# Sample attention in four groups: the next group's scores formed inside the present group's chain

## The edit

The scores of the next group (compressed, window, new window tokens) go onto TensorE's queue between the past values and the turning of the selected weights of the present group. VectorE takes the next group's compressed softmax and past mask between the mask of the selected scores and the mix. The page scores follow the importance product in every group but the first. The turn of the mix goes behind the page scores of the next group, and ScalarE, no longer VectorE, lays it out. Turned tiles use banks 6 and 1 in place of 6 and 0; the small products of banks 1 and 5 move to banks 5 and 4; the columns of maxima and sums alternate between two pairs.

```diff
-S_TURN = (6, 0)
+S_TURN = (6, 1)
...
+            def first_scores(gi):
                 b2 = gi % 3
...
-                if gi:
-                    pe.wait_ge(s_ms, gi)
-                for bb, g, rows, feat, q, at in pairs():
+                if gi:
+                    pe.wait_ge(s_masked, 2 * gi - 1)
+                for bb, g, rows, feat, q, at in pairs(gi):
+                    pe.matmul(PS[rows, 5, 64:64 + SS], q, kv("kw")[feat, at:at + SS], start=True, stop=True)
+                for bb, g, rows, feat, q, at in pairs(gi):
                     mm = pe.matmul(PS[rows, 5, 0:NB], q, KCT[feat, NB * (1 + 2 * gi + bb):NB * (2 + 2 * gi + bb)],
                                    start=True, stop=True)
                 mm.then_inc(s_cmp, 1)
                 pe.wait_ge(sp_loaded[b2], (2 + PAGES) * 16 * (gi // 3 + 1))
                 pe.wait_ge(pool_loaded[b2], PAGES * 16 * (gi // 3 + 1))
...
+                for bb, g, rows, feat, q, at in pairs(gi):
+                    mm = pe.matmul(PS[rows, 0, :], q, KWS[b2][feat, bb, :], start=True, stop=True)
                 mm.then_inc(s_win, 1)
+
+            def page_scores(gi):
...
+            def turn_out(gi):
+                pe.wait_ge(s_mixed, gi + 1)
+                turned_tiles(OC[:, 0, 0, :], [(0, HD)])
...
+            first_scores(0)
+            page_scores(0)
+            for gi in range(4):
+                b2 = gi % 3
+                if gi:
+                    pe.wait_ge(s_masked, 2 * gi)
...
                 pe.wait_ge(s_pc, gi + 1)
...
                 turned_tiles(ST, [(64, 64 + NB)])
-                pe.wait_ge(s_turned, turn)
...
+                if gi:
+                    page_scores(gi)
+                    turn_out(gi - 1)
+                pe.wait_ge(s_turned, turn_base(gi) + 1)
+                if gi:
+                    pe.wait_ge(s_mixed, gi)
...
                 mm.then_inc(s_pv, 1)
+                if gi < 3:
+                    first_scores(gi + 1)
                 pe.wait_ge(s_exp, 2 * gi + 2)
                 turned_tiles(PB[:, 1, :], [(k * P, k * P + P) for k in range(4)])
...
-                pe.wait_ge(s_mixed, gi + 1)
-                pe.transpose(PS[0:HD, 5, 128:256], OC[:, 0, 0, :], ident).then_inc(s_outT, 1)
+            turn_out(3)
...
+            cmp_exp(0)
+            branch_exp(0, 0)
+            for gi in range(4):
+                if gi:
+                    act.wait_ge(s_pv, 3 * gi)
+                move([(PTB[0:NB, 0, 0:P], NB, P)])
+                if gi:
+                    lay_out(gi - 1)
+                act.wait_ge(s_pv, 3 * gi + 1)
+                move([(PTB[:, 0, 0:4 * P], P, 4 * P)])
+                move([(PTB[0:SS, 0, 4 * P:5 * P], SS, P)])
+                branch_exp(gi, 1)
+                if gi < 3:
+                    cmp_exp(gi + 1)
+                act.wait_ge(s_pv, 3 * gi + 2)
+                move([(PTB[:, 0, 0:4 * P], P, 4 * P)])
+                move([(PTB[:, 1, 0:4 * P], P, 4 * P)])
+                move([(PTB[0:SS, 0, 4 * P:5 * P], SS, P)])
+                if gi < 3:
+                    branch_exp(gi + 1, 0)
+            lay_out(3)
...
+            cmp_and_past(0)
+            for gi in range(4):
+                chosen(gi)
+                if gi < 3:
+                    cmp_and_past(gi + 1)
+                mixed(gi)
```

More of the change, by code:

```diff
@@ L322, in build @@
         s_turn, s_turned = sem("s_turn"), sem("s_turned")
-        s_pv, s_mixed, s_outT, s_ms = sem("s_pv"), sem("s_mixed"), sem("s_outT"), sem("s_ms")
+        s_pv, s_mixed, s_ms = sem("s_pv"), sem("s_mixed"), sem("s_ms")
         ms_hi = sem("ms_hi")
@@ L437, in build, with turn_base @@
         N_TURNS = len(TURNS) + 2
+        def turn_base(gi):
+            return 7 * gi - 1 if gi else 0
         def page_numbers(eng, lo, hi):
@@ L792, in _, with pairs @@
             turn = 0
-            for gi in range(4):
-                b2 = gi % 3
[L796 to L802, removed]
+            def pairs(gi):
+                for bb in range(2):
+                    for g in range(G):
+                        j = 2 * bb + g
+                        at = NP_TOK + (2 * gi + bb) * SS
+                        yield bb, g, slice(32 * j, 32 * j + 32), slice(g * HD, g * HD + HD), \
+                            QS[g * HD:g * HD + HD, 2 * gi + bb, :, :].rearrange("p r s -> p (r s)"), at
+            def first_scores(gi):
+                b2 = gi % 3
                 if gi:
-                    pe.wait_ge(s_ms, gi)
-                for bb, g, rows, feat, q, at in pairs():
+                    pe.wait_ge(s_masked, 2 * gi - 1)
+                for bb, g, rows, feat, q, at in pairs(gi):
+                    pe.matmul(PS[rows, 5, 64:64 + SS], q, kv("kw")[feat, at:at + SS], start=True, stop=True)
+                for bb, g, rows, feat, q, at in pairs(gi):
                     mm = pe.matmul(PS[rows, 5, 0:NB], q, KCT[feat, NB * (1 + 2 * gi + bb):NB * (2 + 2 * gi + bb)],
@@ L816, in _ @@
                 mm.then_inc(s_win, 1)
+            def page_scores(gi):
+                b2 = gi % 3
                 for h in range(2):
-                    for bb, g, rows, feat, q, at in pairs():
-                        pe.matmul(PS[rows, 2 + h, :], q, KVP[b2][feat, 8 * bb + 4 * h:8 * bb + 4 * h + 4, 0, :],
+                    for bb, g, rows, feat, q, at in pairs(gi):
+                        mm = pe.matmul(PS[rows, 2 + h, :], q, KVP[b2][feat, 8 * bb + 4 * h:8 * bb + 4 * h + 4, 0, :],
                                   start=True, stop=True)
-                for bb, g, rows, feat, q, at in pairs():
-                    mm = pe.matmul(PS[rows, 4, 0:SS], q, kv("ks")[feat, at:at + SS], start=True, stop=True)
@@ L823, in _ @@
                 mm.then_inc(s_sel, 1)
-                pe.wait_ge(s_pc, gi + 1)
[L825 to L835, removed]
@@ L837, in _, with turned_tiles @@
-                turned_tiles(ST, [(64, 64 + NB)])
-                pe.wait_ge(s_turned, turn)
-                for bb, g, rows, feat, q, at in pairs():
+            def turn_out(gi):
+                pe.wait_ge(s_mixed, gi + 1)
+                turned_tiles(OC[:, 0, 0, :], [(0, HD)])
+            def turned_tiles(src, cols):
+                nonlocal turn
+                if turn >= 2:
+                    pe.wait_ge(s_turned, turn - 1)
+                for n, (lo, hi) in enumerate(cols):
+                    mm = pe.transpose(PS[0:hi - lo, S_TURN[turn % 2], n * P:(n + 1) * P], src[:, lo:hi], ident)
+                mm.then_inc(s_turn, 1)
+                turn += 1
@@ new lines, in _ @@
+            first_scores(0)
+            page_scores(0)
+            for gi in range(4):
+                b2 = gi % 3
+                if gi:
+                    pe.wait_ge(s_masked, 2 * gi)
+                for bb, g, rows, feat, q, at in pairs(gi):
+                    pe.matmul(PS[rows, 4, 0:SS], q, kv("ks")[feat, at:at + SS], start=True, stop=True)
+                pe.wait_ge(s_pc, gi + 1)
+                pe.matmul(PS[:, 4, 64:64 + NB], SMC[:, SC_G:SC_G + P], ST[:, 64:64 + NB], start=True, stop=True).then_inc(s_imp, 1)
+                turned_tiles(ST, [(64, 64 + NB)])
+                if gi:
[4 more added lines that the diff above has]
+                    pe.wait_ge(s_mixed, gi)
+                for bb, g, rows, feat, q, at in pairs(gi):
@@ L1144, in _, with move, lay_out @@
             turn = 0
-            for gi in range(4):
+            def move(dsts):
+                nonlocal turn
+                act.wait_ge(s_turn, turn + 1)
+                for dst, rows, n in dsts:
+                    ins = act.activation(dst, PS[0:rows, S_TURN[turn % 2], 0:n], ACT.Copy)
+                ins.then_inc(s_turned, 1)
+                turn += 1
+            def lay_out(gi):
+                nonlocal turn
+                act.wait_ge(s_turn, turn + 1)
+                for g in range(G):
+                    for bb in range(2):
+                        at = (2 * gi + bb) * SS
+                        src = PS[0:HD, S_TURN[turn % 2], 32 * (2 * bb + g):32 * (2 * bb + g) + 32]
+                        ins = act.activation(MS[g * HD:(g + 1) * HD, :, at:at + SS], src.rearrange("p (r s) -> p r s", r=R), ACT.Copy)
+                ins.then_inc(s_turned, 1)
+                turn += 1
+                act.wait_ge(s_turned, turn)
+                act.sem_inc(s_ms, 1)
@@ L1146, in _, with cmp_exp @@
+            def cmp_exp(gi):
                 act.wait_ge(s_cexp_in, gi + 1)
                 act.activation(ST[:, 32:64], ST[:, 0:32], ACT.Exp, scale=SCALE).then_inc(s_cexp, 1)
[L1149 to L1162, removed]
-                        if gi:
[L1164 to L1173, removed]
+            def branch_exp(gi, kind):
+                act.wait_ge(s_masked, 2 * gi + kind + 1)
+                n = (W_HIST, 8 * P)[kind] + SS
+                col = 2 * (gi % 2) + kind
+                act.activation(PB[:, kind, 0:n], PB[:, kind, 0:n], ACT.Exp, bias=ST[:, 200 + col:201 + col], scale=SCALE,
```

(40 more changed lines are left out.)

## The computation

```python
s_c = jnp.einsum('bqgrd,bngd->bqgrn', qi, kc) * scale
p_c = _masked_softmax(s_c, m_c, (-1,))                  # compressed blocks
o_c = jnp.einsum('bqgrn,bngd->bqgrd', p_c, vc)
imp = jnp.sum(p_c, axis=3)                              # importance, per pair of blocks
...
_, idx = lax.top_k(score, n_top)                        # the selected blocks
s_s = jnp.einsum('bqgrd,bqgksd->bqgrks', qi, k_sel) * scale
o_s = jnp.einsum('bqgrks,bqgksd->bqgrd', _masked_softmax(s_s, m_s, (-2, -1)), v_sel)
...
o_w = jnp.einsum('bqgrk,bkgd->bqgrd', _masked_softmax(s_w, m_w, (-1,)), v_w)   # the window of the past
return gt[..., 0:1] * o_c + gt[..., 1:2] * o_s + gt[..., 2:3] * o_w
```

## Baseline

| | us |
|---|---|
| three runs, median (lowest to highest) | 2936.39 (2933.23 to 2937.81) |
| the profiled execution, its time | 2934.22 |
| the profiled execution, its span | 2932.6 |
| TensorE busy in the span | 2686.8 (92%) |
| VectorE busy | 1433.4 (49%) |
| ScalarE busy | 516.9 (18%) |
| granted TensorE clock, mean | 0.957 |

### Its profile

The page is one execution under the profiler, slowest core; times in us unless marked ns, Lnnn a source line. Parts: engine busy times, 40 slices in busy tenths (PEclk is TensorE's granted clock), DMA queues, the critical chain, the costliest instruction groups (busy, mean ns, idle before and its releaser), DMA issues. The chain is left out here.

```text
span 2932.6 us, 38161 instructions
## 1 busy us (share of the span) xinstructions
PE 2686.8 (92%) x15237; PEld 2473.2 (84%) x15237; DVE 1433.4 (49%) x2166; ACT 516.9 (18%) x722; POOL 738.5 (25%) x447
## 2 busy tenths in 40 slices
PE   8995767899898999999999989798999999999995
PEld 8995434556597999999999978788999999999983
DVE  5998554666435633333333357645533333333334
ACT  3023432333403200000000012222300000000003
POOL 4344220000021322222222222222222222222210
PEclk9998877999999999999999999899999999999998
DMA  4118700000210111111111111111111111111101
GB/s 158 60 36 210 249 1 0 1 1 1 90 44 15 44 43 43 43 43 43 43 43 43 44 37 42 37 37 36 37 43 43 43 43 43 43 43 43 43 7 61
DMA packets 75267, 144.97 MB, mean 49 GB/s; under 512 B 26478, under 2 KB 44142, under 8 KB 75118
## 3 DMA queue, kind: packets, MB, share of 16 engines
q1 hardware_dynamic: 55230, 124.96, 12.9%
q10 hardware_dynamic: 16880, 11.54, 1.3%
q0 software_dynamic: 3072, 7.35, 0.8%
HBM read 134.88 MB, written 13.07 MB: 50 GB/s over the span
## 5 line engine op out<-in xcount | busy, mean ns | idle before, releaser
L632 PE MATMUL PS<-XH,WH 128*128 128x364 f32 x3048 | 681.6, 332 | 50.3 <-DVE XL L1424 14.0
L574 POOL CAST WH<-RAW 128x1024 fp32r<-128x1024 f32 x177 | 207.5, 1172 | 1959.5 <-PE PS L632 1314.0
L632 PE MATMUL PS<-XL,WH 128*128 128x364 f32 x3048 | 678.0, 331 | 0.0
L632 PE MATMUL PS<-XH,WL 128*128 128x364 f32 x3048 | 677.8, 331 | 0.0
L632 PEld LDWEIGHTS PS<-XH,WH 128*128 128x128 f32 x3048 | 535.8, 190 | 52.5 <-issue 27.9
L632 PEld LDWEIGHTS PS<-XL,WH 128*128 128x128 f32 x3048 | 535.4, 190 | 0.0
L632 PEld LDWEIGHTS PS<-XH,WL 128*128 128x128 f32 x3048 | 534.8, 190 | 0.0
L576 POOL TENSOR_TENSOR WL<-RAW,WH 128x1024 fp32r<-128x1024 f32 x177 | 465.6, 2631 | 14.2
L613 PE MATMUL PS<-HH,WH 128*128 128x364 f32 x1056 | 354.0, 335 | 29.4 <-DVE Y L1889 15.2
L1889 DVE TENSOR_TENSOR Y<-Y,PS 128x364 f32<-128x364 f32 x480 | 254.1, 533 | 230.7 <-PE PS L618 225.8
L617 PE MATMUL PS<-HH,WL 128*128 128x364 f32 x1056 | 348.1, 330 | 0.0
(11 more groups left out here) (292 smaller groups left out, 2389.9 us busy)
## 6 DMA issues: line engine op xcount, KB each, us to landing
RAW<-wst SPq DMA_DIRECT2D x174, 512.0 KB, 3.2
XRAW<-xT SPq DMA_DIRECT2D x8, 546.0 KB, 11.9
Y<-xT SPq DMA_DIRECT2D x8, 546.0 KB, 7.3
yT<-Y ACTq DMA_DIRECT2D x3, 1456.0 KB, 9.7
KVP<-cache POOLq DMA_DIRECT2D x32, 128.0 KB, 4.5
KVP<-cache SPq DMA_DIRECT2D x32, 128.0 KB, 4.1
win_old<-win_past SPq DMA_DIRECT2D x1, 4032.0 KB, 19.3
CWK<-cw_k SPq DMA_DIRECT2D x4, 512.0 KB, 6.9
```

The costliest lines, as they stand in the source:

```text
L574: pool.tensor_copy(WH[:, s, :], RAW[:, s, :]).then_inc(hi_done, 1)
L632: mm = pe.matmul(PS[:, 3 * bank_set + c, 0:CH], w, x[:, k, c * CH:(c + 1) * CH], start=(q == 0 and w is hi and x is XH), stop=(q == len(ks ...
```

## Expected

Sample attention (68.8 us) was taken as bound by one unhidden chain across TensorE, VectorE and ScalarE. Group savings of 1.5, 1.5, 2.6 and 1.3 us, 7 of 2936.39, gave 2929.4 us, 8 in 10 between 2925 and 2934.

## Timing with the edit

Faster: a run takes 0.63% less time than it did.

The kernel with the change takes 2914.35 us (median of four runs, 2912.06 to 2916.20) where the kernel before, in the same comparison, takes 2935.94 us (2933.23 to 2937.81): 21.6 us less. The ratio is 0.9937, with a 95% interval of 0.9925 to 0.9949, so it is faster, by 0.6% and clear of the noise. The prediction said 2929.4 us, with 8 chances in 10 between 2925 and 2934.

A forecast was written before the change was run, and what follows sets the result against it.

The forecast's parts named there:

- the price of TensorE's pieces: Third group's old rows: page scores 3.58 us, next window scores 1.93; 5.7 us off the chain, part given back.
- A steadier clock: Sample attention: steadier TensorE work might also raise its clock, worth 1 or 2 us.
- The sum of the overlap: Sample attention's four groups: savings of 1.5, 1.5, 2.6 and 1.3 us, 7 us of 2936.39.
- The delay of the selected branch: Middle groups: next group's scores queue ahead of turning the selected weights, and next scores end late; 2 to 3 us back.
- The rival: First and third groups: early scores wait for pages, saving eaten, about 2939 us; chance of slower by over 0.2% 0.05.
- nothing is saturated: Sample attention, 68.8 us: nothing is saturated; one chain hops between TensorE, VectorE and ScalarE.

## Afterwards

### Why the prediction was too small

**The step that failed was the price of TensorE's pieces.** The prediction added up 7 us of saved time; 21.6 were measured. It took the lengths of the products from the third group of the kernel before: 3.58 us for the page scores, 1.93 for the window scores, 2.24 for turning the selected weights. Those rows were measured at a granted clock of 0.59, that is, mostly at the lower of the two levels, 1.2 GHz. A steadier clock stood beside the sum as an afterthought, "worth 1 or 2 us"; in the stage of the change alone it gave 7.7. The clock was low because TensorE kept standing: in the old order it waited for the exponential (up to 1.7 us), the mix (1.1) and the layout (1.0). The change closed those waits in all groups but the last; in the second, where no load was waited for either, the granted clock was 1.00 (2.4 GHz), and the pieces took 1.92, 1.04 and 1.09 us (the last for eight of the nine turns). By the sum the second group was to fall from 16.1 us to 14.6; it took 9.75.

**The main cause of the outcome, in numbers.** The stage fell from 68.8 to 52.5 us, 16.3 us of the 22.2 between the two spans. In it the same 744 products kept TensorE busy for 39.5 us in place of 47.2 (7.7 us, the clock), and TensorE stood for 13.0 us in place of 21.6 (8.6 us, the overlap). That the clock is a cause of its own was shown by itself: the old kernel, with nothing moved and only 74 idle-time turns added to TensorE in its three gaps, had a clock of 1.00 in three of four groups, a stage of 59.0 us and a time of 2922.06 us against 2934.39. From there the change is 6.5 us away (59.0 to 52.5), and not all of the overlap is in that, since the kernel after ran the stage at a lower clock (0.83 against 0.92). So the two shares depend on which is counted first; that both are large does not. The Trainium skill, "TensorE: Matmul & The Clock Gate", section "A second HAM failure mode: psum-queue depth-cycling", describes the like for another kernel, in bf16: a TensorE that idles briefly but often between groups of products swings between its two clock levels, and loses throughput by it. The trace agrees as far as it goes: a mean of 0.68 in the stage with no wait for another engine inside a group longer than 1.7 us.

**The sum of the overlap came out near by luck.** It put 1.5, 1.5, 2.6 and 1.3 us on the four groups, 7 in all; the time that TensorE stood fell by 8.6. By group it fell by 2.8, 4.1, 1.1 and 0.6 us: the first two gained more than was put on them, the last two less, because of the wait for the loads in the third and a late exponential in the fourth. Start to start, the groups gained 4.0, 6.3, 3.4 and 2.6 us, clock included. The third was put at about 15.5 us and took 14.9, but not for the reasons in the sum: full clock at its start, and then a wait of 2.81 us.

**The delay of the selected branch was put too high.** The early scores were to hold it by 2 to 3 us. In the second group the exponential ended at 339.86 us and the turns began at 340.49: 0.6 us. At full clock the early scores fit almost wholly into the time that TensorE used to stand.

**The rival was real, and smaller than the gain.** Early scores that wait in TensorE's queue for pages not yet landed: it happened in both groups named. In the first the wait was 0.8 us, and the pieces behind it kept their length (1.06 and 1.09 us). In the third it was 2.81 us. The exponential was done at 349.60, but the turns, behind the waiting scores in the queue, began at 354.11; the window scores took 1.93 us and the turning 2.23, so that this group took 14.9 us and not 9.75. With the gap filled by idle turns the same pieces took 1.06 and 1.09 us. A 4 MB copy that ran beside those loads was not the reason: with the copy moved away the wait was 2.44 us and the time 2913.78. The loads go into the buffers of the first group and are issued only once it is done. And "nothing is saturated", as the prediction had it, held for the engines but hardly for the loads: in the first two groups of the kernel before the DMA engines were busy for 0.92 and 0.88 of the time.

**Both halves of the overlap count.** With the next group's scores put back behind the selected products, the stage took 57.3 us and the kernel 2919.66; with the turn and layout of the result put back into the chain, 57.8 us and 2918.00. In both, more than half of the stage's loss (3.0 of 4.8 us, 3.9 of 5.3) was busy time of the same products.

**Outside the stage** lie 5.9 us more, on which the prediction put nothing. About 4 are in the prompt's attention, whose code is the same: 363.1 and 363.0 us in two traces of the kernel before, 358.9 in the kernel after, 359.7 to 361.2 in the five kernels made from these two. It is again the length of the products: the same 1220 kept TensorE busy for 319.0 us before and 314.8 after, at a mean clock of 0.92 and 0.94. What raised that clock is open. The first 50 us had 0.65 in the kernel after and 0.59 before, but three of the five kernels had 0.59 there and took about 361 us.

### What to carry to other kernels

Before a chain's pieces are added up, look at the granted clock of the stretch that they come from: rows at 0.6 hold a price for TensorE's idling and not only for the work, and a change that closes the idle time changes both. Closing waits of about a microsecond, which each seem cheap, can halve the time of the products between them. Idle turns put into the waits show quickly how much of a stage is clock, but here they gained only where they ended before the real work came free; and where work is moved ahead of other work in an engine's queue, ask when its loads land, since a wait there can be paid twice, as the 2.81 us were here: by itself and by the slow pieces behind it.

### What was not expected of the hardware

A tiny VectorE instruction stood still beside a GpSimd memset. In the kernel after, a step of the block choice on 128 by 16 elements (L1600, 0.17 us elsewhere) took 1.59 us in the fourth group; timeline:

```profile
358.88 3.50 POOL L598 MEMSET QLM<- 64x4096 f32 x1 [14.72 <-PE PS L890]
...
360.83 1.59 DVE L1600 TENSOR_SCALAR ST<-ST 128x16 f32<-128x16 f32 x1
```

It ended at 362.42 us, with the memset (362.38). Two kernels made from it (the 4 MB copy later; its gaps filled) had the step start inside the memset as well, and show the same 1.59 us up to the memset's end; in the other three the step fell behind the memset and took 0.17. Other VectorE steps inside the same memset were not held. The step stands in the chain: in the fourth group the mask of the selected scores began 3.9 us after the group's first product (362.66 after 358.72), in the second 2.7 us (336.75 after 334.04), and TensorE's longest wait for an exponential, 1.70 us, is in the fourth group. No run moved the memset, so what that would gain is not shown. The Trainium skill, "SBUF — State Buffer", section "Who interferes with whom", says that VectorE and GpSimd share a pair of ports under an exclusive lock; the trace agrees in that the step ended with the memset.
